# Attention turn reordered, transfers moved between queues, a convolution tap moved to ScalarE and two last-norm rows moved into the next block

## The diff under test

- Turn: TensorE runs fill(before) ahead of values(G-1), ScalarE runs exp(G+1) and the fill ahead of o_copy(G-1), and each exponential waits for its own mask only.
- V loads of stages 2 to 7 are issued by GpSimd; GpSimd's first weight loads wait for five slices of w_ada.
- At quads 84 to 95 SP spreads its loads; the third and fourth weight chunk are loaded at quads 93 and 95. VectorE waits for `gate_bc` where it is used.
- `conv_tap`: ScalarE does the first tap, VectorE three.
- Two OM tiles come ahead of the gate sums. OUT rows are spread four to chunk 0 and four to chunk 1; `W_SEQ` follows. The og transposes are split over chunks 1 and 2.
- `out_final`: tile 0 after chunk 2, tile 1 inside chunk 3, tiles 2 and 3 after convolution 3 of the next block (after pm_out in the last).
- SP: o_load after ZA's weights, y_store and x_load_again one tile at a time at other places of `W_SEQ`.

```diff
 def chunk_fill(a, t):
-    return ([("OUT", a - 1, c, r) for c in range(2) for r in range(4)] + gates)[6 * t:6 * t + 6]
+    rows = [("OUT", a - 1, c, r) for c in range(2) for r in range(4)]
+    return (rows[:4] + gates[:4] + rows[4:] + gates[4:])[6 * t:6 * t + 6]
...
 # tensor_program
         if G + 1 < NQUAD:
             scores(G + 1)
-        if G:
-            values(G - 1)
...
         fill(before)
+        if G:
+            values(G - 1)
         p_transposes(G)
...
+        om_tile(a, 0)
+        om_tile(a, 1)
         e.wait_ge(s.axc, 8 * (a + 1))
         gate_sums(a)
...
-            if t == 1:
-                og_transposes(a)
+            if t in (1, 2):
+                og_transposes(a, t - 1)
...
 # scalar_program
     def exp(G):
-        e.wait_ge(s.sma, 4 * G + 4)
...
         for jj in range(4):
+            e.wait_ge(s.sma, 4 * G + jj + 1)
...
-        if G:
-            o_copy(G - 1)
         if G + 1 < NQUAD:
             exp(G + 1)
...
         fill(before)
+        if G:
+            o_copy(G - 1)
         p_copy(G)
...
+    def conv_tap(a, j):
...
+        if j > 1:
+            e.wait_ge(s.axc, 8 * a + j - 1)
+        e.activation(ca[:], g.xmT[:, j, 0:512], AF.Identity, scale=g.convw[:, j, 0:1]).then_inc(s.atap)
...
     for a in range(NBLK):
+        conv_tap(a, 0)
+        conv_tap(a, 1)
         for j in range(8):
             zm_silu(a, j)
-            if j in (0, 1, 3, 4, 6, 7):
-                conv_silu(a, (0, 1, 0, 2, 3, 0, 4, 5)[j])
+            if j in (1, 2, 4, 5, 7):
+                i = (0, 0, 1, 0, 2, 3, 0, 4)[j]
+                conv_silu(a, i)
+                if i < 6:
+                    conv_tap(a, i + 2)
...
 # vector_program
-            e.wait_ge(s.const[12], 16)
...
-        e.tensor_scalar(ca[:], g.xmT[:, j, 0:512], g.convw[:, j, 0:1], None, ALU.mult).then_inc(s.cv)
...
         for j in range(8):
             conv(a, j)
+            if a > 1 and j == 3:
+                out_final(a - 2, 2)
+                out_final(a - 2, 3)
...
+            if a and t == 3:
+                out_final(a - 1, 1)
             hidden(a, t, 0)
...
-            if a and t > 1:
-                out_final(a - 1, 2 * t - 4)
-                out_final(a - 1, 2 * t - 3)
+            if a and t == 2:
+                out_final(a - 1, 0)
...
     for j in range(8):
         pm_out(a, j)
+    out_final(a - 1, 2)
+    out_final(a - 1, 3)
...
 # gpsimd_program
+    e.wait_ge(s.ada, 5)
...
+        if G < 84 and G % 4 == 1:
+            e.wait_ge(s.pv, G)
+            v_load(G // 12 + 1, G % 12 // 4)
...
 # sync_program
-        elif st < 7 and q in (1, 4, 7):
-            v_load(st + 1, q // 3)
         if G == 84:
...
             load_weights(0)
+        if G == 86:
             load_weights(1)
...
+        if G == 93:
+            load_weights(2)
+        if G == 95:
+            load_weights(3)
...
-        if i == 1 or ck == CK_ZM1 and a:
+        if i == 1 or ck == CK_ZA and a:
             o_load(a)
...
+        if ck == CK_PA and a:
+            y_store(a - 1, 0)
         if ck == CK_XM1 and a > 1:
-            y_store(a - 2)
...
+            y_store(a - 2, 1)
...
+        if ck == CK_ZA and a > 1:
+            y_store(a - 2, 2)
+            y_store(a - 2, 3)
+        if ck == CK_PM1 and a == NBLK - 1:
+            y_store(a - 1, 2)
+            y_store(a - 1, 3)
...
+        if ck == CK_PM1 and a == NBLK - 1:
+            for t in range(4):
+                x_load_again(a, t)
```

More of the change, by code:

```diff
@@ L98, in ring_table @@
         order += [(("ZA", a, r), "A") for r in range(4)]
+        order += [(("OM", a, 0, t), "A") for t in range(2)]
         for i in range(8):
-            order += [(("QKM", a, 2 * i), "A"), (("QKM", a, 2 * i + 1), "A"), (("OM", a, i // 4, i % 4), "A")]
+            order += [(("QKM", a, 2 * i), "A"), (("QKM", a, 2 * i + 1), "A")]
+            if i < 6:
+                order += [(("OM", a, (i + 2) // 4, (i + 2) % 4), "A")]
         for t in range(4):
@@ L414, in build_nc @@
         s.vl = [sem("d_v_load%d" % i) for i in range(3)]
+        s.vlp = [sem("d_v_load_pool%d" % i) for i in range(3)]
         s.od = [sem("d_o_store%d" % i) for i in range(4)]
@@ L451, in build_nc @@
         s.axc = sem("act_conv")
+        s.atap = sem("act_conv_tap")
         s.dset = sem("dve_setup")
@@ L768, in qkm_tiles, with om_tile @@
             m.then_inc(s.pj)
+    def om_tile(a, i):
+        project(("OM", a, i // 4, i % 4), weights(a, CK_OM0 + i // 4), 0, slice(i % 4 * P, (i % 4 + 1) * P))
     def gate_sums(a):
@@ L861, in chunk_steps, with og_transposes @@
             sums(a, t, h)
-    def og_transposes(a):
+    def og_transposes(a, half):
         e.wait_ge(s.fin, 14 * (a + 1))
@@ L917, in tensor_program @@
             qkm_tiles(a, 2 * i, 2 * i + 2)
-            w = weights(a, CK_OM0 + i // 4)
-            project(("OM", a, i // 4, i % 4), w, 0, slice(i % 4 * P, (i % 4 + 1) * P))
+            if i < 6:
+                om_tile(a, i + 2)
             if i == 1:
@@ L1175, in scalar_program @@
             fill_out(f[5])
-            if t == 1:
-                if a:
+            if t in (1, 2):
+                half = t - 1
+                if a and half == 0:
                     e.wait_ge(s.pj, POS[("PA", a - 1, 7)] + 1)
-                for half in range(2):
-                    e.wait_ge(s.ogt, 2 * a + half + 1)
-                    for r in range(2):
-                        m = e.copy(g.ogT[:, :, 2 * half + r:BLK:4],
-                                   g.tA[:, r * 512:(r + 1) * 512].rearrange("p (h j) -> p h j", h=4))
-                    m.then_inc(s.ogc)
+                e.wait_ge(s.ogt, 2 * a + half + 1)
+                for r in range(2):
+                    m = e.copy(g.ogT[:, :, 2 * half + r:BLK:4],
+                               g.tA[:, r * 512:(r + 1) * 512].rearrange("p (h j) -> p h j", h=4))
+                m.then_inc(s.ogc)
         skip_term(a, 0)
@@ L1670, in gpsimd_program, with v_load @@
     head_weights(1, range(4))
+    def v_load(st, grp):
+        h, half = divmod(st, 2)
+        src = g.vd[h, half * HALF:(half + 1) * HALF, :]
+        dst = g.Vr[st % 3]
+        if grp == 0:
+            e.dma_start(out=dst[:, 0:16, :], in_=src.rearrange("(t p) d -> p t d", p=P)).then_inc(s.vlp[0], 16)
+        elif grp == 1:
+            e.dma_start(out=dst[:, 16:32, :].rearrange("p (n r) d -> p n (r d)", n=4),
+                        in_=src.rearrange("(n i r) d -> i n (r d)", n=4, r=4)).then_inc(s.vlp[1], 16)
+        else:
+            e.dma_start(out=dst[:, 32:48, :].rearrange("p c d -> p (c d)"),
+                        in_=src.rearrange("(i c) d -> i (c d)", c=16)).then_inc(s.vlp[2], 16)
+    for h in range(4):
+        e.wait_ge(s.vst[h], 16 * NBLK)
     for G in range(12, 88):
+        if G < 84 and G % 4 == 1:
+            e.wait_ge(s.pv, G)
+            v_load(G // 12 + 1, G % 12 // 4)
         if G % 5 == 2:
@@ L1878, in sync_program @@
             load_weights(0)
+        if G == 86:
             load_weights(1)
-            for i, (dst, src) in enumerate(late):
-                e.dma_start(out=dst, in_=src).then_inc(s.const[10 + i], 16)
+        if 87 <= G < 90:
+            dst, src = late[89 - G]
+            e.dma_start(out=dst, in_=src).then_inc(s.const[99 - G], 16)
+        if G == 93:
+            load_weights(2)
+        if G == 95:
+            load_weights(3)
         o_store(G)
@@ L1890, in o_load, with x_load_again, y_store @@
                         ).then_inc(s.mo[i], 16)
-    def x_load_again(a):
-        for t in range(4):
-            if a:
-                e.wait_ge(s.y[t], 16 * a)
-            e.dma_start(out=g.xr[t][:], in_=g.x[rows(a, t), :]).then_inc(s.xr[t], 16)
-    def y_store(a):
-        for t in range(4):
-            e.wait_ge(s.dfin, 28 * a + 20 + 2 * t + 2)
-            e.dma_start(out=g.y[rows(a, t), :], in_=g.xr[t][:]).then_inc(s.y[t], 16)
+    def x_load_again(a, t):
+        if a:
+            e.wait_ge(s.y[t], 16 * a)
+        e.dma_start(out=g.xr[t][:], in_=g.x[rows(a, t), :]).then_inc(s.xr[t], 16)
+    def y_store(a, t):
+        e.wait_ge(s.dfin, 28 * a + 20 + 2 * t + 2)
+        e.dma_start(out=g.y[rows(a, t), :], in_=g.xr[t][:]).then_inc(s.y[t], 16)
     for i in range(4):
```

95 lines of the change are left out of this document (58 added, 37 removed).

## What the kernel has to compute

```
ada = silu(c) @ w_ada + b_ada;  shift, scale, gate = split(ada, 3)
h = layer_norm(x) * (1 + scale) + shift;  proj = h @ w_in
q_a, k_a, v_a, z_a, x_m, z_m, o_m, g_a, g_m = split(proj)
# A: 4 kv heads of 128; per head three queries: (window, dilation) (128,1), (512,4), (2048,16); rope on q, k
out_g, lse_g = dilated window attention;  o = sum_g softmax(lse)_g * out_g
y_att = (o * silu(z_a)) @ w_pa
# B: mLSTM, 4 heads of 256, chunks of 128
xc = silu(causal_conv(x_m, 4 taps));  qm, km = xc @ w_qm, xc @ w_km / 16;  vm = x_m @ w_vm
gates = [qm, km, vm] @ w_if;  hm = mlstm_chunkwise(qm, km, vm, gates)
y_m = ((layer_norm(sigmoid(o_m) * hm) * w + skip * xc) * silu(z_m)) @ w_pm
merged = sigmoid(g_a) * y_att + sigmoid(g_m) * y_m
res = 2**0.25 * x + gate * (merged @ w_out);  y = layer_norm(res) * ln_g + ln_b
```

## Where the time went without the edit

| | us |
|---|---|
| time before, median of 2 runs (lowest, highest) | 2468.56 (2462.98, 2474.15) |
| the profiled execution, its own time | 2474.72 |
| span of its slowest core | 2473.2 |
| spans of the eight cores | 2437.9 to 2473.2 |
| TensorE busy in the span | 1933.7 |
| VectorE busy | 1519.9 |
| ScalarE busy | 1191.1 |
| GpSimd busy | 158.1 |

### One profiled run, no edit

The page is one execution under the profiler, slowest core; times in us unless marked ns, Lnnn a source line. Parts: engine busy times, 40 slices in busy tenths (PEclk is TensorE's granted clock), DMA queues, the critical chain, the costliest instruction groups (busy, mean ns, idle before and its releaser), DMA issues.

```text
span 2473.2 us, 39168 instructions; the slowest of 8 cores (2437.9 to 2473.2 us)
## 1 busy us (share of the span) xinstructions
PE 1933.7 (78%) x10948; PEld 972.8 (39%) x10948; DVE 1519.9 (61%) x3668; ACT 1191.1 (48%) x2402; POOL 158.1 (6%) x264
## 2 busy tenths in 40 slices
PE   4888767878887568888788797788888887878874
PEld 0444434445454333433333343433433433333332
DVE  4434435766666145666775775775776776666677
ACT  2445755766766445534433534534534534543440
POOL 0000000000000100100200200100110110010010
PEclk8888888989899789999899999998999998988987
DMA  9644346766656741251261261271253153144223
GB/s 231 166 142 142 116 80 118 113 107 106 116 96 123 149 142 69 99 192 69 96 246 69 86 239 69 96 232 69 82 195 129 69 189 136 69 152 173 86 83 122
DMA packets 166959, 313.11 MB, mean 127 GB/s; under 512 B 61152, under 2 KB 112608, under 8 KB 148320
## 3 DMA queue, kind: packets, MB, share of 16 engines
q1 hardware_dynamic: 129680, 286.95, 35.2%
q0 software_dynamic: 37072, 23.66, 9.2%
HBM read 279.31 MB, written 71.70 MB: 142 GB/s over the span
## 4 chain that ended last, share of the span: by engine, by line
PE 52%; ACT 14%; DMA 11%; DVE 11%; issue 10%; DVEq 1%; SPq 1%; ACTq 0%; POOLq 0%; POOL 0%
PE pj L530 8%; PE pj L749 7%; PE pj L569 6%; PE pj L528 5%; DMA wst<-wbf 5%; PE pj L728 4%; PE pj L739 3%; ACT Pb L1021 3%; PE pj L882 3%; DMA od<-Ot 2%; ACT PT L1030 2%; DMA stg<-w_ada 2%; PE pj L549 1%; DVE u L1390 1%; PE pj L767 1%
## 5 line engine op out<-in xcount | busy, mean ns | idle before, releaser
L569 PE MATMUL pj<-wst,hT_all 128*128 128x512 bf16 x1024 | 272.6, 415 | 4.8 <-DMA wst<-w_in 3.2
L749 PE MATMUL pj<-hT,wst 128*128 128x512 bf16 x1024 | 266.9, 389 | 5.2 <-ACT gmT L1084 2.8
L528 PE MATMUL pj<-hT,wst 128*128 128x512 bf16 x1024 | 238.2, 386 | 36.2 <-DMA wst<-wbf 22.2
L530 PE MATMUL pj<-wst,hT 128*128 128x512 bf16 x768 | 199.4, 412 | 38.9 <-ACT qmT L1072 21.5
L1021 ACT ACTIVATE Pb<-sm,Ot 128x256 bf16<-128x256 f32 (+1 forms) x384 | 181.4, 474 | 75.2 <-DVE Ot L1329 68.2
L1329 DVE CUSTOM_DVE_ANT_0 sm<-b,mask_b 128x256 f32<-128x256 f32 (+1 forms) x384 | 128.5, 390 | 124.1 <-PE b L666 49.8
L1228 DVE TENSOR_TENSOR t<-pj,cosT 128x512 f32<-128x512 f32 x128 | 88.4, 691 | 159.1 <-PE pj L569 156.3
L528 PEld LDWEIGHTS pj<-hT,wst 128*128 128x128 bf16 x1024 | 97.6, 99 | 159.8 <-issue 58.1
L739 PE MATMUL pj<-wst,mT 128*128 128x512 bf16 x512 | 134.2, 401 | 30.8 <-DVE u L1390 25.8
L1367 DVE SCALAR_TENSOR_TENSOR cacc<-xmT,convw,cacc 128x512 f32<-128x512 bf16 x192 | 144.3, 751 | 20.4 <-DVE cacc L1367 0.5
L569 PEld LDWEIGHTS pj<-wst,hT_all 128*128 128x128 bf16 x1024 | 102.2, 105 | 115.8 <-issue 37.2
(11 more groups left out here) (203 smaller groups left out, 3744.4 us busy)
## 6 DMA issues: line engine op xcount, KB each, us to landing
wst<-wbf SPq DMA_DIRECT2D x128, 1024.0 KB, 5.0
od<-Ot SPq DMA_DIRECT2D x96, 260.0 KB, 4.1
MO<-od SPq DMA_DIRECT2D x24, 1040.0 KB, 11.4
xt<-x SPq DMA_DIRECT2D x32, 512.0 KB, 7.7
xr<-x SPq DMA_DIRECT2D x32, 512.0 KB, 8.7
y<-xr SPq DMA_DIRECT2D x32, 512.0 KB, 9.0
Vr<-vd SPq DMA_DIRECT2D x24, 512.0 KB, 7.1
wbf<-w_in POOLq DMA_DIRECT2D x11, 1024.0 KB, 14.4
```

What stands on the lines that cost most here:

```text
L528: m = e.matmul(ps, w[:, k, c0:c0 + 128], g.hT[:, k, :], start=k == 0, stop=k == 7)
L530: m = e.matmul(ps, g.hT[:, k, lhs_tokens], w[:, k, :], start=k == 0, stop=k == 7)
L569: m = e.matmul(ps, g.hT_all[:, k, t * P:(t + 1) * P], w[:, k, :], start=k == 0, stop=k == 7)
L749: m = e.matmul(ps, w[:, k, j % 4 * 128:(j % 4 + 1) * 128], g.hT[:, k, :], start=k == 0, stop=k == 7)
```

## On the chip

Run time went down by 4.1%.

The changed kernel takes 2370.56 us, the median of 11 runs (2351.36 to 2418.12), against 2468.67 us for the kernel before (10 runs, 2458.57 to 2479.51). The ratio is 0.9585, with a 95% interval of 0.955 to 0.9619. So it is 98 us faster on the medians, where 160 was forecast; the time lies inside the range. The profiled execution of the changed kernel took 2360.67 us (span 2359.1, core 2), the one of before 2474.72, so the two traces differ by 114 us.

What follows compares the result with a forecast made beforehand. No engine is full; waits between engines bound each stage. Start-up -8, quads -6, -47, -16, block 0 -15, blocks 1 to 7 -87, tail +19: -160 from 2474.7, or 2308.6 on the median, said as 2310; range 2225 to 2400 us.

Steps and rivals of the forecast that it cites:

- the price of the Ot ring: Quads 12 to 83: masks wait longer for stores to free four Ot buffers, 0.3 us per quad, +21 us.
- my 68: Quads 12 to 83: the new turn removes ScalarE's 0.95 us idle per quad, 72 times, -68 us.
- rival (4): Attention: two quads last the landing plus 4 us; store landings above about 11 us make it slower; chance 0.04.
- Rival (1): Quads 12 to 83: the Ot store ring takes the attention's place, 0 and not -47, 2357 us; chance 0.15.
- -12.5 each: Blocks 1 to 7: three quarters of -16.7 us per block, seven times, -87 us in all.
- -4.9, -1.4, -2.7 and -3.3: Per block, us: final rows off chunk 3, one row off chunk 2, ogT copy halved, OUT rows four and four.
- the -3.4 for the weights of ZA, PM and ZM: Per block: ZA's weights ahead of MO and x, y transfers spread, -2.4 us; -1 at PM and ZM.
- I count the early half of a block as -1 in all: Early half of a block: first tap off VectorE and OM tiles, against a 4 us TensorE stop in ZA; -1 us.
- The -4.7 on VectorE for the first tap: Per block: the first tap leaves VectorE for ScalarE, -4.7 us on VectorE.
- its mechanism: Tail: SP loads OUT0 only after final rows, their stores and x loads, so OUT starts late; +19 us.
- (2): Blocks: the stop in ZA costs what the chunks save, -2 us per block, 2382 us; chance 0.11.
- Rival (3): Whole kernel: everything gives, attention at ScalarE's bound, blocks -17 us each, 2232 us; chance 0.08.

Runs made afterwards that it cites:

- the square above: Quads 12 to 83, mean over cores: old turn 435.5 us with four Ot buffers, 428.3 with six; new turn 408.9 with four, 352.9 with six.
- e7: Changed kernel with all V loads issued by SP as before; 2393.42 us median, ratio 0.9531.
- e2: Changed kernel with six Ot buffers instead of four and the sine table in bf16; 2334.92 us median, ratio 0.9304.
- f1: Changed kernel with six Ot buffers, OUT weights first in the last block, MO behind OM0's weights, final rows behind convolution 7, their stores behind OM0; 2263.26 us.
- e6: Changed kernel with the four final rows back after chunks 2 and 3, SP's order as changed; 2407.09 us median, ratio 0.9675.
- e5: Changed kernel with final rows 2 and 3 behind convolution 7 and their stores behind OM0's weights; 2349.80 us median, ratio 0.9442.
- e4: Changed kernel with the MO loads issued after OM0's weights, not after ZA's; 2329.84 us median, ratio 0.9417.
- e8: Changed kernel with the first tap back on VectorE, so all four taps there; 2388.47 us median, ratio 0.9537.
- f4: Changed kernel with GpSimd's first weight loads no longer waiting for five slices of w_ada; 2378.55 us, one run.
- e3: Changed kernel with x tiles 0, 1 and both OUT weights loaded ahead of SP's final-row waits in the last block; 2349.18 us median, ratio 0.9447.

## Review

### Why the prediction was right and wrong

**Which waits go: right but for one.** The wait for P, for gate_bc, for ZM's and ZA's weights, the one before PA and that for ogT all went, each to about the size given. The one for the eviction of OUT rows was to lose 3.3 us of 3.7 a block and lost 0.6: a gate tile waits for it now, 3.1 us in each block. Most of what the sum missed is in what comes next.

**Quads 12 to 83: the step that failed is the price of the Ot ring.** "I charge 0.3 us per quad, +21". What the turn takes away was about what I removed, 75 us by the square above for my 68. The ring's price was 56 us, more than two and a half times the +21. The later O copy is not where it lies: it starts 3.35 us after the P copy (458.51 to 461.86), where it took 1.96, so 1.4 us of slack went and not 2.5. What I left out is that the quad itself shrinks, and a store's time is counted in quads. By the relation of rival (4), two quads last for the landing plus 4 us. I estimate from it that two quads of 3.83 us leave 3.7 us for a landing, and one of 3.83 with one of 6.2 leaves 6.0. Half of all stores take more than 5.2 us, and half of those beside a cast and a V load more than 8.0. So the fast quads are cut off whenever a few stores in a row land late, and the stores don't have to be slow on average. I used this relation only for landings of 11 us and more, and never at the speed that the new turn reaches. Rival (1), the ring takes all, gave 0; the runs lie between it and the forecast, -20 of -47 (-27 on the mean of the cores).

The Trainium skill (DMA: Bandwidth & Descriptors, "Issuing engines are not separate DMA queues") says that it doesn't matter to the transfers which engine started them. e7 agrees: 116.7 us of waits with the loads on SP, 115.7 on GpSimd. By the same token it shows no gain from taking the V loads out of the stores' queue. Whether the V loads themselves make the ring dear, as rival (1) had it, is open: no run took them away, and in the trace the long landings are those beside a cast.

**Quads 84 to 95: -9 for -16** (-7 on the means). gate_bc is gone, but here too the mask waits for stores, and a wait that wasn't there before is new: TensorE stood 7.9 us for the weights of the first XM tile of block 0, at 774.83 us (the row of `pj L536` in the first fence of waits). With six buffers the stage takes 51 to 57 us (e2) and 51 to 61 (f1).

**Blocks: -8.8 for -12.5 each, all of it in the early half.** From the gate sums to the next PM the block went from 151.9 to 136.5 us, of which 3.8 are the two OM tiles moved ahead: -11.6. Of the terms of the forecast, those that lie in this half (-4.9, -1.4, -2.7 and -3.3) are -12.3, three quarters of it 9.2. From PM to the gate sums it went from 42.9 to 49.4, of which 3.8 are moved: +2.7. Here the forecast had -1, and the -3.4 for the weights of ZA, PM and ZM, whose waits lie in this half too. The step that failed is "I count the early half of a block as -1 in all". The stop in ZA was foreseen at 4 us and is 3.15, and e6 shows that it isn't what sets the time. Left out was the queue behind the moved transfers on SP: OM0's weights behind 3 MB of MO and 1 MB of y. In the change they land 43.7 us after PM; in e5, with the y stores put behind them, 39.8; in e4, with MO put behind them, 37.8. Two OM tiles ahead of the gate sums, which were to cover a wait, now ask for these weights earlier still. e4 gives back 4 us a block by one line.

The -4.7 on VectorE for the first tap was counted inside the early half; e8 shows nothing for it in blocks 1 to 7.

**Start-up: right in kind, -18 for -8.** I said that four slices land some 4 us sooner. The median of the eight went from 24.2 to 12.7 us, and f4 shows that the wait makes all of it. That it gave more than I took was luck, and it hid a little of the two misses.

**Tail: right, +18.3 for +19,** and its mechanism is shown by e3, which takes 14 us of it out by order alone. **Block 0** (-18 for -15, -14 on the means) and **quads 0 to 11** (-6 for -6, -3 on the means) were right as far as the stage numbers go; no run tested them alone.

That the time lies inside the range says little for these steps: the range was made wide enough, 2225 to 2400, to hold rivals (1) and (2) as well.

Rival (3), everything gives, was priced at 2232. f1, with the new waits cured, comes to 2263: that case was there to be had, but only with more edits than the change makes.

### What to carry to other kernels

When a turn becomes shorter, every ring of buffers that is emptied by a DMA loses slack: what one turn saved, times the turns that lie between the last write of a buffer and its next use (two here, with four buffers). Set what is left against the long landings of the trace, not the median, and price the ring before the turn. When transfers move on a queue, list what then stands behind each of them and when that is needed: here one moved line was worth 28 us, and the order of the last loads another 14. Count the bytes in front of a transfer as well as the waits: issued 2.4 us sooner behind the same 4 MB, OM0's weights landed 0.4 us sooner (e6). Test a reordering and its ring in a square of four kernels, since neither alone shows what either is worth.
